# Column sums of the mLSTM stage: four rounded matmuls with a one-column matrix in place of three fp32 matmuls with two output rows

## The edit

`DS` becomes 512 wide, so it holds the whole sum, its first 128 columns copied by GpSimd. ScalarE rounds `DS` and the summed squares (`DH`, `SH`), VectorE takes the rests (`DL`, `SL`), and TensorE sums each by a 128-column matrix whose only non-zero column (column 0 or 1) is one. The four matmuls stand where `ml_b2` stood; the two in `ml_b` go. The loads of `XT` also share four semaphores where they had eight.

```diff
+        ROW = sb("ROW", [P, 256], F32R)
+        DH, DL, SH, SL = G[0][:, 6, :], G[1][:, 6, :], G[0][:, 7, :], G[1][:, 7, :]
+        ROWS = [ROW[:, 127 - r:255 - r] for r in range(2)]
...  TensorE
-                open_bank(4)
-                e.wait_ge(sem["ds"], 3 * h + 3)
-                e.matmul(PSB[4][0:2, 0:128], pick[:, 0:2], Wq[:, 0:128], start=True, stop=False)
-                e.matmul(PSB[4][0:2, 128:512], pick[:, 0:2], DS[:, q, :], start=False, stop=False).then_inc(sem["dd"])
-
-            def ml_b2(h):
-                e.wait_ge(sem["mss"], h + 1)
-                e.matmul(PSB[4][0:2, :], pick[:, 1:3], TMP[:, 0, :], start=False, stop=True).then_inc(sem["mb2"])
+
+            def ml_b2(h):
+                e.wait_ge(sem["rlo"], 2 * h + 1)
...
+                open_bank(4)
+                e.matmul(ps(4), ROWS[0], DH, start=True, stop=False)
+                e.matmul(ps(4), ROWS[0], DL, start=False, stop=False)
+                e.wait_ge(sem["rlo"], 2 * h + 2)
+                e.matmul(ps(4), ROWS[1], SH, start=False, stop=False)
+                e.matmul(ps(4), ROWS[1], SL, start=False, stop=True).then_inc(sem["mb2"])
...  ScalarE
+            def rows_hi(h):
+                e.wait_ge(sem["ds"], 4 * h + 4)
+                if h:
+                    e.wait_ge(sem["mb2"], h)
+                e.activation(DH, DS[:, h % 2, :], ACT.Copy).then_inc(sem["rhi"])
+                e.wait_ge(sem["mss"], h + 1)
+                e.activation(SH, TMP[:, 0, :], ACT.Copy).then_inc(sem["rhi"])
...
                     ml_b(h)
+                    rows_hi(h)
                     if h:
                         ml_c(h - 1)
                         hi()
...  VectorE
+            def rows_lo(h):
+                e.wait_ge(sem["rhi"], 2 * h + 1)
+                e.tensor_tensor(DL, DS[:, h % 2, :], r32(DH), ALU.subtract).then_inc(sem["rlo"])
+                e.wait_ge(sem["rhi"], 2 * h + 2)
+                e.tensor_tensor(SL, TMP[:, 0, :], r32(SH), ALU.subtract).then_inc(sem["rlo"])
...
                     ml_b(h)
                     if h:
                         ml_c(h - 1)
+                    rows_lo(h)
+                    if h:
                         lo()
                     og(2 * h)
...  GpSimd
-                e.tensor_tensor(D, Wq[:, 128:512], Wq[:, 512:896], ALU.add).then_inc(done)
+                e.tensor_tensor(D[:, 128:512], Wq[:, 128:512], Wq[:, 512:896], ALU.add).then_inc(done)
...
+                e.tensor_copy(D[:, 0:128], Wq[:, 0:128]).then_inc(done)
```

More of the change, by code:

```diff
@@ L257, in build @@
         ar.at = at0
-        WR, DS = ar.take(2, 1280), ar.take(2, 384)
+        WR, DS = ar.take(2, 1280), ar.take(2, S)
+        DH, DL, SH, SL = G[0][:, 6, :], G[1][:, 6, :], G[0][:, 7, :], G[1][:, 7, :]
+        ROWS = [ROW[:, 127 - r:255 - r] for r in range(2)]
         SHIFT = CSB[:, 512:512 + 128 * EARLY]
-        pick = cc("pick")
         def rev(q, n):
@@ L843, in ml_b @@
                     free[b] = (("msq", 2 * h + e_ + 1),)
+            def ml_b2(h):
+                e.wait_ge(sem["rlo"], 2 * h + 1)
+                if h == 0:
+                    e.wait_ge(sem["pad"], 4)
                 open_bank(4)
-                e.wait_ge(sem["ds"], 3 * h + 3)
-                e.matmul(PSB[4][0:2, 0:128], pick[:, 0:2], Wq[:, 0:128], start=True, stop=False)
-                e.matmul(PSB[4][0:2, 128:512], pick[:, 0:2], DS[:, q, :], start=False, stop=False).then_inc(sem["dd"])
-            def ml_b2(h):
-                e.wait_ge(sem["mss"], h + 1)
-                e.matmul(PSB[4][0:2, :], pick[:, 1:3], TMP[:, 0, :], start=False, stop=True).then_inc(sem["mb2"])
+                e.matmul(ps(4), ROWS[0], DH, start=True, stop=False)
[3 more added lines that the diff above has]
+                e.matmul(ps(4), ROWS[1], SL, start=False, stop=True).then_inc(sem["mb2"])
                 free[4] = (("dr", h + 1),)
@@ L1367, in ml_a @@
                 if h > 1:
-                    e.wait_ge(sem["dd"], h - 1)
+                    e.wait_ge(sem["nd"], 2 * h - 2)
+                    e.wait_ge(sem["ds"], 4 * h - 4)
                 for i in range(4):
@@ L1384, in ml_b @@
                     if h:
-                        e.wait_ge(sem["mb2"], h)
+                        e.wait_ge(sem["rlo"], 2 * h)
                     e.activation(TMP[:, e_, :], ps(b), ACT.Square).then_inc(sem["msq"])
+            def rows_hi(h):
[5 more added lines that the diff above has]
+                e.activation(SH, TMP[:, 0, :], ACT.Copy).then_inc(sem["rhi"])
             def ml_c(h):
@@ L1678, in merge @@
                     e.wait_ge(sem["mm"], NO["wo", k] + 1)
-                    e.wait_ge(sem[f"d_r{k}"], 16)
+                    e.wait_ge(sem[f"d_r{k % 4}"], 32)
                     add_gated(k, WIDE[k % 4], mod_col(16 + k), "res_x")
@@ L2163, in gpsimd @@
                 e.wait_ge(sem["mrg"], 3 * n + 1)
-                e.dma_start(XT[:, n, :], X[:, S * n:S * n + S]).then_inc(sem[f"d_r{n}"], 16)
+                e.dma_start(XT[:, n, :], X[:, S * n:S * n + S]).then_inc(sem[f"d_r{n % 4}"], 16)
             e.wait_ge(sem["mrg"], 24)
@@ L2182, in gpsimd @@
             e.memset(CT[:, 1, 0:3], 0.0).then_inc(sem["pad"])
+            e.memset(r32(ROW[:]), 0.0).then_inc(sem["pad"])
+            e.wait_ge(sem["pad"], 3)
+            e.memset(r32(ROW[:, 127:128]), 1.0).then_inc(sem["pad"])
             for h in range(4):
@@ L2186, in gpsimd @@
                 if h > 1:
-                    e.wait_ge(sem["dd"], h - 1)
-                e.tensor_tensor(D, Wq[:, 128:512], Wq[:, 512:896], ALU.add).then_inc(done)
[L2189 to L2192, removed]
+                    e.wait_ge(sem["rlo"], 2 * h - 3)
+                e.tensor_tensor(D[:, 128:512], Wq[:, 128:512], Wq[:, 512:896], ALU.add).then_inc(done)
+                e.wait_ge(done, 4 * h + 1)
+                e.tensor_tensor(D[:, 256:512], D[:, 256:512], Wq[:, 896:1152], ALU.add).then_inc(done)
+                e.wait_ge(done, 4 * h + 2)
+                e.tensor_tensor(D[:, 384:512], D[:, 384:512], Wq[:, 1152:1280], ALU.add).then_inc(done)
+                e.tensor_copy(D[:, 0:128], Wq[:, 0:128]).then_inc(done)
         block = ctx.enter_context(nc.Block())
```

## The computation

```python
s = jnp.einsum('bhtd,bhsd->bhts', qc, kc) * wts
num = jnp.einsum('bhts,bhsv->bhtv', s, vc) + ...
den = jnp.sum(s, axis=-1) + ...
h = num / jnp.maximum(jnp.abs(den), jnp.exp(-m_t))[..., None]
...
hc = _rmsnorm(hc, on_g.reshape(C_HEADS, C_V))        # mean of squares over 256 columns
y = (hc * jax.nn.sigmoid(og)).reshape(bsz, seq, MIX_W)
```

## Baseline

| what | value |
|---|---|
| median of three runs | 1849.4 us |
| span of the profiled execution | 1847.1 us |
| TensorE (PE) busy | 1827.0 us, 99% |
| VectorE (DVE) busy | 976.0 us, 53% |
| ScalarE (ACT) busy | 741.8 us, 40% |
| GpSimd (POOL) busy | 40.6 us, 2% |
| chain that ended last | PE 95%, DVE 2%, ACT 1%, issue 1% |
| 1388 to 1408 us (the second head) | PE 20.00, DVE 11.86, ACT 13.36, POOL 2.53 us busy; granted PE clock 1.00 |

### Profiler output for the unedited kernel

One profiled execution on the slowest core, in us unless ns is written; L12 is line 12 of the kernel. 1 busy time (PEld: TensorE's weight loads), 2 busy tenths in 40 slices (PEclk: granted clock), 3 DMA queues, 4 the chain that ended last, 5 costly groups with the idle time before them and its releaser, 6 DMA issues.

```text
span 1847.1 us, 21015 instructions
## 1 busy us (share of the span) xinstructions
PE 1827.0 (99%) x8572; PEld 1483.7 (80%) x8572; DVE 976.0 (53%) x1419; ACT 741.8 (40%) x1059; POOL 40.6 (2%) x77
## 2 busy tenths in 40 slices
PE   6999999999999999999999999999999999999999
PEld 5787788888888888877888888887876788888887
DVE  8486546753444465776553434355735554444342
ACT  4455533542322343567441423244455433323231
POOL 0000000000000000010000000000011000000000
PEclk9999999999999999999999999999999999999999
DMA  8465453232222223211222222222221223222222
GB/s 326 141 196 179 162 178 119 92 110 96 97 97 97 97 92 120 69 46 46 92 92 103 92 97 96 98 96 92 80 80 50 77 84 111 96 97 96 99 96 75
DMA packets 54881, 196.65 MB, mean 106 GB/s; under 512 B 6385, under 2 KB 6641, under 8 KB 54786
## 3 DMA queue, kind: packets, MB, share of 16 engines
q1 hardware_dynamic: 52128, 187.72, 29.1%
q0 software_dynamic: 2368, 7.38, 1.5%
q10 hardware_dynamic: 290, 0.22, 0.0%
HBM read 193.15 MB, written 2.14 MB: 106 GB/s over the span
## 4 chain that ended last, share of the span: by engine, by line
PE 95%; DVE 2%; ACT 1%; issue 1%; DMA 0%; SPq 0%; DVEq 0%; ACTq 0%
PE ps L325 27%; PE ps L327 27%; PE ps L326 27%; PE ps L361 2%; PE ps L362 2%; PE ps L363 2%; PE ps L840 1%; PE ps L461 1%; PE ps L705 1%; PE ps L745 1%; PE ps L542 0%; PE ps L827 0%; PE ps L516 0%; DMA XT<-in_X 0%; PE ps L379 0%
## 5 line engine op out<-in xcount | busy, mean ns | idle before, releaser
L325 PE MATMUL ps<-R0h,WH 128*128 128x512 f32 x1248 | 492.6, 395 | 3.0 <-DVE R0l L1542 2.5
L326 PE MATMUL ps<-R0l,WH 128*128 128x512 f32 x1248 | 487.0, 390 | 0.0
L327 PE MATMUL ps<-R0h,WL 128*128 128x512 f32 x1248 | 487.0, 390 | 0.0
L989 ACT ACTIVATE WH<-RAW 128x1024 fp32r<-128x1024 f32 x298 | 313.6, 1053 | 400.4 <-PE ps L327 351.9
L1485 DVE TENSOR_TENSOR WL<-RAW,WH 128x1024 fp32r<-128x1024 f32 x298 | 364.5, 1224 | 193.1 <-ACT WH L989 188.8
L325 PE MATMUL ps<-R1h,WH 128*128 128x512 f32 x984 | 384.2, 390 | 0.6 <-issue 0.6
L327 PE MATMUL ps<-R1h,WL 128*128 128x512 f32 x984 | 383.3, 390 | 0.0
L326 PE MATMUL ps<-R1l,WH 128*128 128x512 f32 x984 | 383.2, 389 | 0.0
L325 PEld LDWEIGHTS ps<-R0h,WH 128*128 128x128 f32 x1248 | 234.8, 188 | 60.3 <-issue 8.6
L327 PEld LDWEIGHTS ps<-R0h,WL 128*128 128x128 f32 x1248 | 234.8, 188 | 49.3
L326 PEld LDWEIGHTS ps<-R0l,WH 128*128 128x128 f32 x1248 | 234.9, 188 | 48.0 <-issue 0.7
(11 more groups left out here) (303 smaller groups left out, 1374.0 us busy)
## 6 DMA issues: line engine op xcount, KB each, us to landing
RAW<-in_W SPq DMA_DIRECT2D x338, 512.0 KB, 3.2
ARENA<-in_W SPq DMA_DIRECT2D x12, 512.0 KB, 10.5
XT<-in_X SPq DMA_DIRECT2D x4, 512.0 KB, 8.0
ARENA<-bias_scratch POOLq DMA_DIRECT2D x8, 256.0 KB, 4.3
XT<-in_X POOLq DMA_DIRECT2D x8, 256.0 KB, 3.7
out_x<-XT SPq DMA_DIRECT2D x8, 256.0 KB, 2.0
ARENA<-bias_scratch POOLq DMA_DIRECT2D x8, 128.0 KB, 3.7
con<-in_CON POOLq DMA_DIRECT2D x1, 514.0 KB, 3.6
```

What stands on the lines that cost most here:

```text
L325: e.matmul(ps(b), wh, hi, start=first, stop=False)
L326: e.matmul(ps(b), wh, lo, start=False, stop=False)
L327: return e.matmul(ps(b), wl, hi, start=False, stop=last)
L989: e.activation(slot(n)[0], src, ACT.Copy).then_inc(sem["w_hi"])
```

## Expected

TensorE was taken to bound the kernel through the four heads. Losses of 2.1, 2.0 and 0.8 us in heads 1 to 3, less 1.2 us gained in head 0, gave +3.7 us; predicted 1852.8 us, 8 in 10 between 1849.2 and 1854.8.

## Measured

The kernel needs nearly the same time, 0.27% more.

The kernel got slower. The median of six runs is 1854.94 us (1852.58 to 1855.36), that of the kernel before 1849.51 us (1848.68 to 1849.76). The ratio is 1.0027, 95% interval 1.0018 to 1.0037. Five of the six runs of the changed kernel have a mean granted TensorE clock of 0.999 and take 1854.8 to 1855.4 us, the sixth has 1.000 and takes 1852.58 us; all the runs of the kernel before that list a clock show 1.000.

The account below looks back on a forecast made before the run.

Parts of the forecast that it names:

- TensorE's own work shrinks by 1.2 us a head: TensorE, each head: 2.11 us of fp32 pairs and changeover go, four rounded matmuls add 0.92 us; 4.8 us less in four heads.
- From head 1 on the rests come late, by VectorE's order: VectorE makes the rests only after the previous head's `ml_c`; in head 1 that ends at 1403.24, `SL` ready near 1404.6.
- the losses forecast for heads 2 and 3: Head 2, same order as head 1: about 2.0 us lost; head 3, `ml_c` ending some 0.25 us sooner: about 0.8 us.
- Head 1 loses 2.1 us: Second projection in head 1 starts near 1405.2, where before it started at 1402.89 and carried 0.20 us of changeover.
- VectorE's extra 1.4 us a head delays nothing else: Projection weights are split far enough ahead that VectorE's two added subtractions per head, 1.4 us, should hold up nothing else.
- If the rests were ready the whole 4.8 us would come through, 1844.6 us: Strongest opposite case: `ml_c` moves forward with its spread, rests ready when TensorE arrives; faster by over 0.2% got 0.11.
- each matmul taken out counts in full: TensorE through the four heads: busy without a gap, so every matmul removed, and every wait added, counts in full.

## Review

### Why the prediction was right in its direction and 2.1 us short

The prediction was 1852.8 us, 3.4 us slower than before; measured were 1854.94 us, 5.4 us slower, just past the upper end of the range, 1854.8 us. As a ratio that is 0.27% slower; the prediction had given a change within 0.2% a slightly better chance (0.47) than a slower kernel (0.42).

The main cause of the outcome is that TensorE waits for the rests, what is left over from the rounding, which two of the four new matmuls take in. VectorE makes them behind all of the previous head's `ml_c`, and TensorE, which had no gap in the four heads before the change, now stands idle for 2.33, 1.84 and 1.71 us ahead of the new matmuls in heads 1 to 3, 5.9 us in all. With only the place of the two subtractions changed, into the middle of `ml_c`, these waits vanished and the kernel took 1848.68 us, 6.3 us less. With the fp32 matmuls kept and only the wait for the rests added to the extra work of the other engines, it took 1857.98 us, against 1850.68 us without the wait.

- *TensorE's own work shrinks by 1.2 us a head.* Right: head 0, which has no `ml_c` ahead of the rests, became 1.34 us shorter, and with the rests made inside `ml_c`, so that they came in time, heads 0 and 3 became 1.33 and 1.39 us shorter. The matmuls are a gain.
- *From head 1 on the rests come late, by VectorE's order.* Right, in place and size: in head 1 the first rest starts at 1402.97, as the last subtraction of `ml_c` ends, and the losses forecast for heads 2 and 3, 2.0 and 0.8 us, were measured as 2.00 and 0.71 us.
- *Head 1 loses 2.1 us.* This is the step that failed: it lost 3.64 us. The sum priced an idle stretch by its length alone. After the 2.33 us of idle time the granted clock fell from 1.00 to 0.53 and 0.61 in the next two stretches of 2 us, and the matmuls up to the transposes took 8.22 us instead of 6.73, 1.49 us more. With seven filler matmuls put into the gap of heads 1 to 3 the same matmuls took 6.71 us, the clock stayed at 1.00 in every run, and the kernel took 1853.65 us, 1.3 us less in spite of more work. The loss of 2.15 us that is left for head 1 is what was forecast. In five of six runs of the changed kernel the mean clock is 0.999; the one without took 1852.58 us, 0.2 us from the forecast.
- *VectorE's extra 1.4 us a head delays nothing else.* Wrong, though it hardly shows in this kernel. With the added work of the other engines alone, and TensorE's work as before, the kernel took 1850.68 us, 1.2 us more than the 1849.46 of before. The interval of that ratio (0.9998 to 1.0016) includes no change, but the trace shows the wait: 0.93 us of the spread in head 2, for the bank of the next scores, which VectorE empties 0.86 us later than before. In the changed kernel the spread waits 0.56 and 1.03 us in heads 1 and 2 for another reason: VectorE's score products start 6.46 us after the head's first matmul, as before (6.47 us), and TensorE comes about 1 us sooner, the two fp32 pairs being gone. VectorE does not wait for the spread there, so the rests come no later for it.
- *If the rests were ready the whole 4.8 us would come through, 1844.6 us.* They would not, in this order: with the rests in time the kernel took 1848.68 us, 0.8 us under the kernel before with an interval that includes no change (ratio 0.9983 to 1.0003). In head 2 TensorE then waits 2.10 us for the bank of the scores, and behind that the clock falls for 1.59 us in the profiled execution. The premise that failed is that each matmul taken out counts in full. From head 1 to head 2 the kernel before took 21.15 us on TensorE and 21.15 us on VectorE, measured between its score products: TensorE was busy without a gap, yet VectorE and ScalarE had no slack either. With the rests inside `ml_c` TensorE needed 20.59 us and VectorE 21.67, and the difference came back as the wait.

### What to carry to other kernels

Before moving work from a busy engine to an idle one, write down when the consumer arrives, the moved time taken off, and when the producer's in-order program lets it deliver; a producer with 40% idle time can still be late, and where its subtractions stand in its program was worth 6.3 us here, more than the matmuls themselves (1.3 us in each of four heads). A busy share of 99% on one engine does not say that the others have slack: compare how long each takes from one round to the next. Here a wait of 2 us or so on TensorE cost its length and in some executions another 1.5 us of lower clock, so a new gap of this size is to be priced as a range with both ends. When one wait is taken away, look for the next chain right behind it before counting the gain.

### What the runs showed of the hardware

- The clock fell behind some idle stretches and not behind others that were no shorter. Profiled executions: it fell after 2.10, 2.33 and 2.56 us of idle time, and not after 1.84 us, nor after 2.43 us in the kernel with the fp32 sums and the wait. With the rests inside `ml_c` five of ten runs of the same program have a mean clock of 0.999 and five of 1.000, some 2 us apart. The length of one gap doesn't settle it.
- Rounded matmuls that write 128 output rows, of which two are wanted, took no longer than those of the projections: in head 0, where nothing is waited for, the four of them start 0.23 us apart (1.34 us less for head 0 in all), where the pair of fp32 matmuls with two output rows took 0.95 us. A rounded matmul with only two output rows was not run.
- VectorE's first subtraction took 1.23 us instead of 0.68 us in head 0 of the changed kernel, while GpSimd was adding blocks. GpSimd's copy of 128 columns, during the second, took 0.76 us instead of 0.29 us (timelines of VectorE and of GpSimd; the copy of 0.29 us is that of the first head's sum):

```profile
1378.08 1.23 DVE L2052 TENSOR_TENSOR R1l<-ARENA,R1h 128x512 fp32r<-128x512 f32 x1
1379.23 0.94 DVE L2054 TENSOR_TENSOR R1l<-TMP,R1h 128x512 fp32r<-128x512 f32 x1
```

```profile
1367.31 0.29 POOL L2218 COPY ARENA<-ARENA 128x128 f32<-128x128 f32 x1
...
1378.84 0.79 POOL L2217 TENSOR_TENSOR ARENA<-ARENA 128x128 f32<-128x128 f32 x1
1379.57 0.76 POOL L2218 COPY ARENA<-ARENA 128x128 f32<-128x128 f32 x1
```

The Trainium skill, "GPSIMD Engine Reference", section "1. Specifications", says that the two engines share their SBUF interfaces and contend when a VectorE instruction has two SBUF inputs; the trace agrees, with 0.55 us more for VectorE and 0.47 us for GpSimd where they overlapped. TensorE waited for neither in head 0.
